# Two weighings of modulation tiles placed at other weight pairs of a two-layer diffusion backbone

## The chip, the cores and the metric

The kernel runs on one core of a Trainium2 chip. A core has TensorE (PE; its weight loads are listed apart as PEld), VectorE (DVE), ScalarE (ACT), GpSimd (POOL) and SyncE (SP, which here only issues DMAs). The metric is the device time of one execution in microseconds. Before the change it is 1568.32 us, the median of three runs (1568.27, 1568.32 and 1571.11).

## The reference

256 latent tokens and 256 context tokens of width 2048 go through two layers. Each layer normalises its rows, scales and shifts them, mixes the tokens, and adds the gated result back:

```
shift, scale, gate       = split(silu(c)     @ ada_w[i] + ada_b[i], 3)      # for the latent tokens
shift_c, scale_c, gate_c = split(silu(c_ctx) @ ada_w[i] + ada_b[i], 3)      # for the context tokens
h = rmsnorm(x, norm_w[i]) * (1 + scale) + shift
x = x + gate * mixer(h, hc)
```

The mixer of layer 0 is a bidirectional chunked gated linear attention (GLA) with 4 heads (keys of 256, values of 512); it projects `h` by `gla_w_in` to q, k, v and a gate g, and the result by `gla_w_out`. The mixer of layer 1 is a differential softmax attention with 8 heads, with `diff_w_in` and `diff_w_out`. The change touches only the work that computes the modulations, the product of `silu(c)` and `silu(c_ctx)` with `ada_w`.

## The kernel before, in words

**The weight stream.** All large projections are one stream of weight pairs. A chunk is 512 columns of a weight matrix and all its 2048 rows, cut into 8 pairs of 2 times 128 rows. Chunks are numbered: head h of the GLA has chunks 3h (queries and keys), 3h+1 (values) and 3h+2 (gate), the output projection of layer 0 is chunks 12 to 15 (`OUT0` is 12), then come the attention heads and the last projection. So the last GLA head has chunks 9, 10 and 11. Below, (10, 3) is pair 3 of chunk 10; pairs count from 0, so (12, 2) is the third pair of the first output chunk.

**One pair.** SP loads a pair into one of four slots of `w_raw` (line 510). ACT copies it to `w_hi` (`split`, line 667) once PE has finished the pair that had the slot, DVE takes the remainder to `w_lo` (`low`, line 1694), and PE multiplies high and low parts by high and low parts of the activations, three matmuls for each product (line 1194). ACT and DVE prepare pairs some three or four ahead of PE. Every engine runs its own list of instructions strictly in the order in which the kernel writes it.

**Weighings.** After the first modulations, which PE computes at the start, the other 8 halves of `ada_w` (1024 columns each) are computed behind the projections by DVE. A half has 16 tiles of 128 rows. Weighing one tile (`weigh`, lines 1716 and 1718) is two DVE instructions, one for `c` and one for `c_ctx`, each 128 x 1024 elements: the tile times one value per partition, added to an accumulator. There are 128 weighings. The table `WEIGH_AT`, made by `weigh_places` and `weigh_table`, says behind the `low` of which pair each one is done; it is written by hand as triples (chunk, pair, count), and the tiles are dealt out to these places in order. A move of a place therefore also renumbers the tiles between the old and the new place.

**The tile loads.** Two buffers hold tiles. SP issues the load of tile m at the pair where tile m-2 is weighed, behind the loads of weight pairs that stand there (`load_chunk`), and waits until tile m-2 has been weighed (line 490). DVE waits for the tile to land.

**The folds.** When all 16 tiles of a half are weighed, POOL writes the accumulator to DRAM and adds its 128 rows up by a chain of accumulating DMAs (`fold_half`, lines 633 to 646). For the first three halves the first of those additions waits until 8 tiles of the next half are weighed: for the third half (number 2) that is weighing 55. Halves 4 and 5 are summed by PE instead (line 1154).

**Around chunk 9 and 10.** In the last head, DVE does pairs (9, 4) to (9, 7), then (10, 0) to (10, 2), then moves the queries and keys of chunk 9 out of their PSUM banks (lines 1972 and 1974). PE, after chunk 9, does four small gate products (line 1365) and starts chunk 10 at line 1194, for which these banks have to be free.

**Around chunk 11 and 12.** Behind pair 6 of chunk 11 PE computes the last of four sets of scores (line 1369). DVE meanwhile does pairs (12, 0), (12, 1) and (12, 2), each followed by two remainders of activations (line 1952), and then, after the fourth set, copies and masks the scores into `at` (lines 2033 to 2044), ACT rounds them to `at_hi` (line 840), and DVE takes the remainder `at_lo` (line 2049). PE, after chunk 11, multiplies these by the values (`head_outputs`, lines 1422 to 1424); its first matmul waits for the first third of `at_lo`. Only then comes chunk 12. In the first three heads the places behind the next chunk's pair 3 come after `at_lo`, and none is at its pair 2.

Of the kernel before, what the change touches and what calls it, by code (L numbers as in the profile page):

```python
# [36 lines left out]
OUT0 = 3 * G_HEADS  # L37
# [10 lines left out]
def weigh_places():  # L48

    at_ = []  # L50
    for h in range(G_HEADS):
        c = 3 * h
        if h > 0:
            n = 1 if h < 3 else 2
            at_ += [(c, 5, n), (c, 6, n), (c, 7, n), (c + 1, 0, 1), (c + 1, 1, 1)]
        at_ += [(c + 1, 3, 1), (c + 1, 7, 2), (c + 2, 0, 1), (c + 2, 1, 1), (c + 2, 3, 1)]
        if h < G_HEADS - 1:
            at_ += [(c + 2, 6, 2 if h < 2 else 1), (c + 3, 0, 1)]
            at_ += [(c + 3, 1, 1)] if h < 2 else []
            at_ += [(c + 3, 3, 3)]  # L60
        if h == 0:
            at_ += [(c + 3, 4, 2), (c + 3, 5, 1)]
    at_ += [(OUT0, 3, 2), (OUT0, 5, 2), (OUT0, 6, 1), (OUT0, 7, 2)]
    for c in (OUT0 + 1, OUT0 + 2):
        at_ += [(c, 3, 1), (c, 4, 2), (c, 5, 2), (c, 6, 2)]
        if c == OUT0 + 1:
            at_ += [(c, 7, 2), (c + 1, 0, 1), (c + 1, 1, 1)]
    at_ += [(OUT0 + 2, 7, 1), (OUT0 + 3, 3, 2), (OUT0 + 3, 4, 1), (OUT0 + 3, 5, 2), (OUT0 + 3, 6, 1), (OUT0 + 3, 7, 2)]
    for h in range(1, A_HEADS - 1):
        c = DIFF + 2 * h  # L70
        at_ += [(c, 1, 1), (c, 7, 2), (c + 1, 0, 2), (c + 1, 1, 1)]
    return at_


def weigh_table():


    table = []
    for c, p, n in weigh_places():
        at_ = c * PAIRS + p  # L80
        for _ in range(n):
            m = len(table)
            if m < WEIGHS and not (m and m % NK == 0 and at_ < table[-1] + 2) and (m < 6 * NK or c > DIFF):
                table.append(at_)
    assert len(table) == WEIGHS and table[6 * NK - 1] <= (OUT0 + 3) * PAIRS + 7
    return table
# [2381 lines left out]
```

How the kernel before makes its waits and increments, by code:

```python
    def wait(self):  # L218
        self.eng.wait_ge(self.sem, self.n)
# [240 lines left out]
            def startup_quad(n):  # L460
                slot, _ = startup_slot(n)
                if 4 <= n < 7:
                    sp.wait_ge(ada_used, n - 3)
                elif 7 <= n < 11:
                    sp.wait_ge(xt_ok, NK)
                elif 11 <= n < 13:
                    sp.wait_ge(ada_used, n - 6)
                elif n >= 13:
                    sp.wait_ge(ada_used, n - 5)
                first, count, begin, _ = GROUPS[group_of(n)]
                i, cols = n - begin, slice(first * P, (first + count) * P)
                quad = quad_slot[slot] if count == 4 else quad_slot[slot].rearrange("p j (a n) -> p (j a) n", a=2)
                for k in range(8 // count):
                    sp.dma_start(quad[:, 2 * k:2 * k + 2], aw0[:, 8 // count * i + k, 0:2, cols])\
                        .then_inc(ada_in[slot], 16)
# [1 line left out]
            def modulation_tile(m):  # L481
                i, k = m // NK, m % NK
                layer, part = ((0, 2), (1, 0), (1, 1), (1, 2))[i // 2]
                if m < 2:
                    sp.wait_ge(ada_used, QUADS)
                else:
                    sp.wait_ge(weighed, m - 1)
                first = part * D + i % 2 * HALF_COLS
                sp.dma_start(ada_tile[:, m % 2], io["ada_w"][layer][k * P:(k + 1) * P, first:first + HALF_COLS])\
                    .then_inc(tile_in[m % 2], 16)
# [1187 lines left out]
        @block.vector  # L1679
# [222 lines left out]
            dve.wait_ge(const_in, CONSTS)
```

## Time and profile before

| | |
|---|---|
| time, median of three runs | 1568.32 us |
| span of the profiled execution | 1565.8 us |
| PE busy | 1537.5 us (98%) |
| DVE busy | 1159.0 us (74%) |
| ACT busy | 606.8 us (39%) |
| mean granted clock of TensorE | 0.996 |
| DMA, mean over the span | 179 GB/s |

The span runs from the first to the last instruction of the profiled execution. For that execution no other time was kept; the median of the runs lies 2.5 us over its span, and that is what lies around the instructions. Matmuls are pipelined: a busy row lists a matmul of 512 columns with 0.39 us, while the next one starts 0.23 us after it. In a timeline the bracket behind a row gives the time for which the engine stood idle ahead of it, and who ended the idle time.

### The profile page before, as it was taken

What the parts mean: (1) busy time and instruction counts of PE and PEld (TensorE: products, weight loads), DVE (VectorE), ACT (ScalarE), POOL (GpSimd) and SP (SyncE); (2) the same over time, 40 slices, a digit from 0 to 9 for tenths busy, and PEclk for the clock granted to TensorE, in tenths of its full rate; (3) what the DMA queues carried; (4) which work ended last, traced back from release to release, by engine and by line L of the source; (5) the groups of instructions that cost most, each with busy time, mean ns of one, the idle gap of its engine ahead of it and who ended that gap; (6) DMA issues with size and microseconds to landing.
All of it is one profiled execution on the core that took longest, in us unless ns stands there. A gap on an engine that the chain in (4) does not pass through costs nothing.

```text
span 1565.8 us, 19419 instructions
## 1 busy us (share of the span) xinstructions
PE 1537.5 (98%) x7554; PEld 1251.8 (80%) x7554; DVE 1159.0 (74%) x1795; ACT 606.8 (39%) x933; POOL 45.6 (3%) x67
## 2 busy tenths in 40 slices
PE   5999999999999999999999999999999999999998
PEld 3567888888888878888888788888888888888887
DVE  4544878887787789677887787768676868675865
ACT  4222434433354334543232444333443424343642
POOL 1000000001001001001000000000010000000000
PEclk9999999999999999999999999999999999999999
DMA  9996344654646376347786254545464454442554
GB/s 329 363 371 217 111 149 135 205 176 131 200 141 185 103 240 186 112 137 211 255 245 226 95 168 142 180 148 174 147 179 155 142 169 150 123 150 80 186 178 149
DMA packets 184960, 279.50 MB, mean 179 GB/s; under 512 B 17838, under 2 KB 116728, under 8 KB 183684
## 3 DMA queue, kind: packets, MB, share of 16 engines
q1 hardware_dynamic: 170576, 256.65, 51.0%
q0 software_dynamic: 3392, 10.53, 2.9%
q10 hardware_dynamic: 10900, 11.08, 2.4%
q8 instruction: 59, 0.97, 0.2%
q14 instruction: 33, 0.27, 0.1%
HBM read 270.87 MB, written 12.62 MB: 181 GB/s over the span
## 4 chain that ended last, share of the span: by engine, by line
PE 90%; DVE 4%; DMA 3%; SPq 1%; issue 1%; ACT 1%; ACTq 0%; DVEq 0%
PE bank L1194 71%; PE bank L1651 5%; DMA ada_w<-in_ada_w 3%; PE bank L1369 2%; DVE ada_w L1718 2%; PE bank L1131 2%; SPq L478 1%; PE bank L1279 1%; PE bank L1422 1%; PE bank L1280 1%; PE bank L1281 1%; PE bank L1424 1%; PE bank L1423 1%; PE bank L1603 1%; PE bank L1605 0%
## 5 line engine op out<-in xcount | busy, mean ns | idle before, releaser
L1194 PE MATMUL bank<-w_lo,acts_hi 128*128 128x512 f32 x1536 | 605.0, 394 | 2.1 <-DVE work L1972 1.6
L1194 PE MATMUL bank<-w_hi,acts_lo 128*128 128x512 f32 x1536 | 598.3, 390 | 0.0
L1194 PE MATMUL bank<-w_hi,acts_hi 128*128 128x512 f32 x1536 | 598.2, 389 | 0.0
L667 ACT ACTIVATE w_hi<-w_raw 128x1024 fp32r<-128x1024 f32 (+1 forms) x296 | 304.8, 1034 | 615.8 <-PE bank L1194 525.6
L1694 DVE TENSOR_TENSOR w_lo<-w_raw,w_hi 128x1024 fp32r<-128x1024 f32 (+1 forms) x296 | 350.0, 1192 | 163.7 <-ACT w_hi L667 163.2
L1194 PEld LDWEIGHTS bank<-w_lo,acts_hi 128*128 128x128 f32 x1536 | 288.3, 188 | 69.0 <-issue 6.4
L1194 PEld LDWEIGHTS bank<-w_hi,acts_lo 128*128 128x128 f32 x1536 | 288.3, 188 | 60.8
L1194 PEld LDWEIGHTS bank<-w_hi,acts_hi 128*128 128x128 f32 x1536 | 288.5, 188 | 57.2
L1718 DVE SCALAR_TENSOR_TENSOR ada_w<-ada_w,silu_p 128x1024 f32<-128x1024 f32 x210 | 261.5, 1280 | 38.4 <-DMA ada_w<-in_ada_w 35.2
L1194 PE MATMUL bank<-acts_hi,w_lo 128*128 128x512 f32 x208 | 84.1, 404 | 3.4 <-DVE acts_lo L1813 1.7
L1194 PE MATMUL bank<-acts_hi,w_hi 128*128 128x512 f32 x208 | 82.5, 397 | 0.0
L1194 PE MATMUL bank<-acts_lo,w_hi 128*128 128x512 f32 x208 | 82.3, 396 | 0.0
L1194 PEld LDWEIGHTS bank<-acts_hi,w_lo 128*128 128x128 f32 x208 | 39.9, 192 | 17.3 <-issue 9.3
L1651 PE MATMUL bank<-w_lo,acts_hi 128*128 128x512 f32 x124 | 48.8, 394 | 0.6 <-DVE w_lo L1694 0.6
L1651 PE MATMUL bank<-w_hi,acts_lo 128*128 128x512 f32 x124 | 48.3, 390 | 0.0
L1651 PE MATMUL bank<-w_hi,acts_hi 128*128 128x512 f32 x124 | 48.3, 389 | 0.0
L1194 PEld LDWEIGHTS bank<-acts_lo,w_hi 128*128 128x128 f32 x208 | 40.0, 192 | 8.7
L1194 PEld LDWEIGHTS bank<-acts_hi,w_hi 128*128 128x128 f32 x208 | 40.1, 193 | 8.0
L1369 PEld LDWEIGHTS bank<-work 128*64 128x64 f32 (+1 forms) x512 | 37.8, 150 | 4.9
L1369 PE MATMUL bank<-work 128*64 128x64 f32 (+2 forms) x512 | 40.7, 256 | 0.0
L758 ACT ACTIVATE work<-work 128x512 f32<-128x512 f32 x16 | 10.1, 633 | 70.4 <-DVE work L1922 70.4
L638 POOL DMA_DIRECT2D fold_dram<-fold_dram x36 | 28.3, 785 | 277.8 <-DVE ada_w L1718 151.2
(239 smaller groups left out, 1524.5 us busy)
## 6 DMA issues: line engine op xcount, KB each, us to landing
ada_w<-in_ada_w SPq DMA_DIRECT2D x144, 512.0 KB, 4.6
w_raw<-in_diff_w_in SPq DMA_DIRECT2D x256, 256.0 KB, 3.0
w_raw<-in_gla_w_in SPq DMA_DIRECT2D x64, 512.0 KB, 4.5
u<-in_ada_w SPq DMA_DIRECT2D x32, 512.0 KB, 9.5
w_raw<-in_gla_w_out SPq DMA_DIRECT2D x32, 512.0 KB, 4.8
w_raw<-in_diff_w_out SPq DMA_DIRECT2D x32, 512.0 KB, 4.8
w_raw<-in_gla_w_in SPq DMA_DIRECT2D x40, 256.0 KB, 3.7
w_raw<-in_gla_w_in SPq DMA_DIRECT2D x48, 128.0 KB, 3.5
```

Of the source, the lines that this page charges most:

```text
L478: sp.dma_start(quad[:, 2 * k:2 * k + 2], aw0[:, 8 // count * i + k, 0:2, cols])\
L638: pool.dma_start(rows[0:left], rows[left:2 * left], accum_op=ALU.add, max_dma_last_dim=4 * HALF_COLS).then_inc(fold, 16)
L667: act.activation(w_hi[:, s, :, 0:w], raw[:, s, :, 0:w], ACT.Copy).then_inc(w_hi_ok, 1)
L1131: last = pe.matmul(bank[6 + g % 2][row:row + 32, 0:count * P], silu_p[:, per * i + k, :], quad[:, 2 * k + m, :], start=(i == 0 and k < 2), ...
L1194: last = pe.matmul(bank[b][:], a, w, start=(k == 0 and i == 0), stop=(k == NK - 1 and i == 2))
L1279: pe.matmul(b[:], wl, hi[:, k, :], start=(k == 4 * g), stop=False)
L1280: pe.matmul(b[:], wh, hi[:, k, :], start=False, stop=False)
L1281: last = pe.matmul(b[:], wh, lo[:, k, :], start=False, stop=(k == 4 * g + 3))
L1369: return pe.matmul(out_, k_part, q_part, start=start, stop=True, skip_group_check=True)
L1651: last = pe.matmul(bank[b][:], a, w, start=(k == 0 and i == 0), stop=(k == NK - 1 and i == 2))
L1694: dve.tensor_tensor(w_lo[:, s, :, 0:w], raw[:, s, :, 0:w], w_hi[:, s, :, 0:w].bitcast(F32), ALU.subtract)\
L1718: last = dve.scalar_tensor_tensor(acc, ada_tile[:, m % 2], by, acc, ALU.mult, ALU.add)
```

## The change

Two places of one weighing each, behind (10, 0) and (10, 1), are taken out for the last head. One place of two weighings, behind (12, 2), is added.

```diff
@@ -52,7 +52,8 @@
         c = 3 * h
         if h > 0:
             n = 1 if h < 3 else 2
-            at_ += [(c, 5, n), (c, 6, n), (c, 7, n), (c + 1, 0, 1), (c + 1, 1, 1)]
+            at_ += [(c, 5, n), (c, 6, n), (c, 7, n)]
+            at_ += [(c + 1, 0, 1), (c + 1, 1, 1)] if h < 3 else []
         at_ += [(c + 1, 3, 1), (c + 1, 7, 2), (c + 2, 0, 1), (c + 2, 1, 1), (c + 2, 3, 1)]
@@ -60,7 +61,7 @@
-    at_ += [(OUT0, 3, 2), (OUT0, 5, 2), (OUT0, 6, 1), (OUT0, 7, 2)]
+    at_ += [(OUT0, 2, 2), (OUT0, 3, 2), (OUT0, 5, 2), (OUT0, 6, 1), (OUT0, 7, 2)]
```

By the table, weighings 54 to 61 move and no others:

| weighing | before | after |
|---|---|---|
| 54 | (10, 0) | (10, 3) |
| 55 | (10, 1) | (10, 7) |
| 56 | (10, 3) | (10, 7) |
| 57 | (10, 7) | (11, 0) |
| 58 | (10, 7) | (11, 1) |
| 59 | (11, 0) | (11, 3) |
| 60 | (11, 1) | (12, 2) |
| 61 | (11, 3) | (12, 2) |

The loads of tiles 56 to 63 move with them, each to the pair where the tile two before it is weighed. The number of weighings behind every pair other than (10, 0), (10, 1) and (12, 2) stays as it was.

## Rows read from the trace of the kernel before

**Rows 1.** the page: busy us of each engine; the chain that ended last.
```profile
PE 1537.5 (98%) x7554; PEld 1251.8 (80%) x7554; DVE 1159.0 (74%) x1795; ACT 606.8 (39%) x933; POOL 45.6 (3%) x67
...
PE 90%; DVE 4%; DMA 3%; SPq 1%; issue 1%; ACT 1%; ACTq 0%; DVEq 0%
```

**Rows 2.** who PE waited for: us in total, times, longest.
```profile
PE bank L1194 <- DVE work L1972: 1.6, 1, 1.6
```

**Rows 3.** timeline (start us, duration us, idle before): PE, end of chunk 9.
```profile
584.82 1.14 PE L1365 MATMUL bank<-gate_zT,gate_a 32*128 32x512 f32 x8
587.61 0.47 PE L1194 MATMUL bank<-w_lo,acts_hi 128*128 128x512 f32 x1 [1.65 <-DVE work L1972]
```

**Rows 4.** timeline: PE and DVE, same place of the head before.
```profile
443.42 1.14 PE L1365 MATMUL bank<-gate_zT,gate_a 32*128 32x512 f32 x8
444.49 0.50 PE L1194 MATMUL bank<-w_lo,acts_hi 128*128 128x512 f32 x1
...
442.17 1.37 DVE L1972 TENSOR_SCALAR work<-bank 128x512 f32<-128x512 f32 x2 [0.34 <-PE bank L1194]
```

**Rows 5.** timeline: DVE over the first pairs of chunk 10.
```profile
583.24 2.48 DVE L1718 SCALAR_TENSOR_TENSOR ada_w<-ada_w,silu_p 128x1024 f32<-128x1024 f32 x2
585.64 1.22 DVE L1694 TENSOR_TENSOR w_lo<-w_raw,w_hi 128x1024 fp32r<-128x1024 f32 x1
586.77 1.28 DVE L1972 TENSOR_SCALAR work<-bank 128x512 f32<-128x512 f32 x2
```

**Rows 6.** timeline: ACT, high part of chunk 10's third pair.
```profile
580.91 1.06 ACT L667 ACTIVATE w_hi<-w_raw 128x1024 fp32r<-128x1024 f32 x1 [2.54 <-PE bank L1194]
```

**Rows 7.** timeline: DVE, weighings in a row and what follows.
```profile
613.99 5.07 DVE L1718 SCALAR_TENSOR_TENSOR ada_w<-ada_w,silu_p 128x1024 f32<-128x1024 f32 x4
618.96 1.22 DVE L1694 TENSOR_TENSOR w_lo<-w_raw,w_hi 128x1024 fp32r<-128x1024 f32 x1
```

**Rows 8.** timeline: DVE, last head's scores and first output pairs.
```profile
660.78 0.69 DVE L1918 TENSOR_TENSOR work<-work 128x512 f32<-128x512 f32 x1 [5.46 <-PE bank L1369]
...
679.95 1.29 DVE L1952 TENSOR_TENSOR acts_lo<-u,acts_hi 128x512 fp32r<-128x512 f32 x2
681.27 0.42 DVE L2033 COPY work<-bank 128x256 f32<-128x256 f32 x1
...
684.38 1.90 DVE L2049 TENSOR_TENSOR at_lo<-work,at_hi 128x512 fp32r<-128x512 f32 x3
```

**Rows 9.** timeline: PEld where the last head's outputs begin.
```profile
685.19 0.19 PEld L1422 LDWEIGHTS bank<-v_lo,at_hi 128*128 128x128 f32 x1 [0.29 <-issue]
```

**Rows 10.** timeline: DVE ahead of the same outputs, head before.
```profile
535.18 0.96 DVE L1694 TENSOR_TENSOR w_lo<-w_raw,w_hi 128x768 fp32r<-128x768 f32 x1 [2.31 <-ACT w_hi L667]
536.64 0.42 DVE L2033 COPY work<-bank 128x256 f32<-128x256 f32 x1 [0.51 <-PE bank L1369]
```

**Rows 11.** stretches: us, busy of PE, PEld, DVE, ACT, POOL; clock, DMA.
```profile
34.50:44.50 10.00, 8.32 (x44) 5.98 (x44) 6.66 (x13) 2.95 (x5) 0.00 (x0) 0.50 1.10 353
79.00:79.50 0.50, 0.50 (x2) 0.37 (x2) 0.50 (x2) 0.33 (x1) 0.00 (x0) 0.50 1.05 381
585.00:590.00 5.00, 3.35 (x19) 2.16 (x19) 5.00 (x8) 1.68 (x2) 0.85 (x1) 1.00 0.90 252
700.00:820.00 120.00, 120.00 (x557) 98.82 (x556) 92.13 (x88) 33.83 (x50) 6.31 (x8) 1.00 0.77 235
```

**Rows 12.** timeline: PE around the fall of the clock.
```profile
78.64 0.70 PE L1194 MATMUL bank<-acts_hi,w_lo 128*128 128x512 f32 x1 [1.73 <-DVE acts_lo L1813]
...
82.11 0.41 PE L1194 MATMUL bank<-acts_lo,w_hi 128*128 128x512 f32 x1
```

**Rows 13.** landing of the tile loads; DVE and PE at chunk 11's start.
```profile
DMA to landing us min/median/max: 3.5/4.4/8.1
...
635.31 0.35 DVE L1939 TENSOR_SCALAR work<-work,g_tot 128x256 f32<-128x256 f32 x1
...
639.26 2.54 PE L1369 MATMUL bank<-work 128*128 128x256 f32 x32
```

## The prediction

> **What bounds the kernel now.** I read the page first. PE is busy 98% of the span and carries 90% of the chain that ended last [rows 1], so a change elsewhere moves the time only where PE waits for it. The second view is the list of what PE waited for. Behind the start-up it holds very little; one entry concerns the place of the change, a single wait of 1.6 us for DVE at line 1972 [rows 2]. The third is PE's timeline around it: after the gate products of chunk 9, PE starts chunk 10 only at 587.61, having stood idle for 1.65 us [rows 3]. The same step one head earlier has no such wait, 444.49 following 443.42 [rows 4]. The fourth is DVE's timeline at both ends of the move. What the reader is to see there is that DVE is late for PE at the old place by a little, and exactly on time for PE at the new one.
>
> **Removed at (10, 0) and (10, 1).** Each weighing takes DVE 2.48 us; the second one starts at 583.24, the pair (10, 2) follows at 585.64, and the move out of the banks, for which PE waits, at 586.77 [rows 5]. Without the two, DVE could begin (10, 2) at 585.64 - 2 x 2.48 = 580.7, but ACT delivers its high part only at 580.91 + 1.06 = 581.97 [rows 6]. DVE is then through it at about 581.97 + 1.22 = 583.2. What is late next is chunk 9 itself: one head earlier DVE stood ready, waited 0.34 us for PE, and began line 1972 1.25 us before PE's gate products (442.17 against 443.42) [rows 4]. Here that would be 584.82 - 1.25 = 583.6, later than 583.2, so this place becomes like the one of the head before. From the gate products to the first matmul of the next chunk is 587.61 - 584.82 = 2.79 us here [rows 3] and 444.49 - 443.42 = 1.07 us there [rows 4]. The gain is 2.79 - 1.07 = 1.72 us. Its bounds are 0 (something else holds the banks) and 1.72 (PE has no more to give); I take 1.72, since the other head shows it.
>
> **Added at (12, 2).** Two weighings are four DVE instructions. Four in a row hold DVE up by 618.96 - 613.99 = 4.97 us [rows 7]. They stand between the low part of (12, 2), which ends where line 1952 starts at 679.95, and everything that the last head's outputs need: two remainders, the copies and masks from 681.27 on, `at_lo` from 684.38 on [rows 8]. DVE has no idle time among these rows; its last wait for PE is far ahead, at 660.78, after 5.46 us of idling [rows 8]. From there the work is tied to PE's progress, so it moves with PE and no room comes from PE's earlier start. And PE has no slack either: the first third of `at_lo` ends near 684.38 + 0.68 = 685.06 (a third of 1.90 us, and some overlap), and PE's weight load for the outputs comes at 685.19, after a small hole of 0.29 us [rows 9]. So all 4.97 us fall on PE as one wait ahead of line 1422. The bounds: one head earlier DVE idled 2.31 us and 0.51 us ahead of the same copies [rows 10]; with that room the cost would be 4.97 - 2.82 = 2.15 us. The upper end is 4.97 plus what a late tile would add; the landing takes 4.4 us in the median and 8.1 at most [rows 13], but tiles 60 and 61 are ordered at (11, 1) and (11, 3), seven and more pairs ahead. I take 4.97.
>
> Queued behind the two on DVE are the scores' copies, on ACT the rounding of them (`at_hi`), pair (12, 3) and the evacuation of the gate chunk; all of these start later by what PE starts later, and PE needs the evacuated banks only after the outputs. The two weighings behind (12, 3) come after `at_lo` as before, and their tiles 62 and 63 are now ordered when weighings 60 and 61 are done. For tile 62 that is near 679.95 - 1.72 + 2.48 = 680.7, and `at_lo` alone begins at 684.38 - 1.72 + 4.97 = 687.6, so it has 6.9 us and more to land, where the median is 4.4 [rows 13]; tile 63 has as much. SP waits there for these weighings ahead of the load of (12, 7), which has to wait for (12, 3) anyway.
>
> **Moved without a price.** The loads of tiles 56 to 61 follow their weighings with the same distances as before; SP passes no weight pair that it does not pass now. POOL's additions for half 2 wait for weighing 55 and so begin at (10, 7), just as tile 57 is loaded. If that load slipped from the median to the worst, 8.1 - 4.4 = 3.7 us [rows 13], DVE would be through the second set of score operands at 635.66 + 3.7 at most, about when PE comes to them at 639.26 [rows 13]; both are 1.7 us earlier after the change. I cost it at 0, with at most 0.5 us if the cover runs out. The fold's end is needed only when half 3 is folded, behind (12, 3).
>
> **The clock.** A wait of 5 us is longer than any that PE has after its start-up. What waits do to the clock is to be seen at the start: after a wait of 1.73 us among small matmuls the granted clock was 0.50 [rows 11], the lower level, 1.2 GHz, from 78.64 to about 82.11 [rows 12]. In these 3.47 us at half speed up to 1.7 us are lost. From 34.5 to 44.5 it stayed at 0.50 for 10 us [rows 11], up to 5.0 us lost. The wait of 1.65 us in dense work at 587 left it at 1.00 [rows 11]. Ours is three times as long. I take one short fall, 1.7 us; the bounds are 0 and 5.0. The Trainium skill, TensorE: Matmul & The Clock Gate, section "HAM oscillation — how this bites in real kernels", says that a long enough wait throttles PE again, and that what comes next starts at half rate. By that rule the fall comes here; by the dense row at 587 alone it would not. The rows of the start agree with the rule.
>
> Nothing behind takes the loss back: from 700 to 820 PE is busy for all of 120 us [rows 11].
>
> **The sum.** -1.72 + 4.97 + 1.7 = +4.95 us. The span goes from 1565.8 to 1570.7, and with the 2.5 us that lie between span and median the time from 1568.32 to 1573.3.
>
> **The rivals.**
> The stall comes but the clock holds: -1.72 + 4.97 = +3.25, 1571.6 us. For it speaks the dense row at 587; against it the length of the wait.
> The other side: the two weighings are hidden ahead of the copies, and only the old wait goes, -1.72, 1566.6 us. It needs DVE to stand idle for 4.97 us between (12, 2) and line 2033, where the trace shows none; it beats the kernel before from an idle time of 3.25 us on. The 2.82 us one head earlier would not do: 2.15 - 1.72 = +0.4 us, no change.
> The banks of chunk 9 come free no earlier, since another pair or its load holds DVE: no gain, 4.97 + 1.7 = +6.7, 1575.0 us. Against it stands the head before.
> The clock falls for long, as at 34.5: 3.25 + 5.0 = +8.3, 1576.6 us. At the start it had stretches with little work on both sides; here PE is dense at once.
>
> **How the numbers follow.** Forecast 0.60, clock holds 0.18, other side 0.08, no gain 0.07, long fall 0.04, none of these 0.03. A measurement of this kernel tells a change from none at about 0.2%, 3.1 us. The forecast, no gain and the long fall are slower by more, 0.71; the case of 3.25 us lies at the bound and gives about half, and with the rest this makes slower 0.80, same 0.13, faster 0.07. The range reaches down below the clock's holding and up past the case without gain: 1570.8 to 1575.6. It leaves out the other side and the long fall.
>
> **What would show it.** PE starts chunk 10 about 1.1 us after the gate products, with no wait for line 1972. Ahead of line 1422 stands a wait of about 5 us for `at_lo`, and in the stretch behind it a granted clock below 1.00, with first matmuls listed near 0.7 us [rows 12] in place of 0.39. DVE shows four weighing instructions in a row between (12, 2) and line 1952. A PE wait at line 1422 much under 4 us, or one still standing at line 1972, would make the prediction wrong in that term; a clock at 1.00 behind the wait takes away the third.

## The result, and the profile after

The changed kernel takes 1574.18 us (median of six runs, 1573.11 to 1575.71), the kernel before 1568.74 us in the same comparison (six runs, 1567.48 to 1571.11). The ratio is 1.003, with a 95% interval of 1.0020 to 1.0041: slower by 5.4 us, and by 0.2% at the lower end of the interval. The profiled execution took 1575.45 us; its span is 1573.6 us, with 1.9 us around it. A second comparison gave 1575.13 against 1568.55 us, ratio 1.0045 (1.0033 to 1.0057).

All line numbers behind the edit are one higher than before: line 1422 is now 1423, 1972 is 1973, and so on.

The page of the changed kernel, answering to [rows 1]:

```profile
PE 1540.7 (98%) x7554; PEld 1254.0 (80%) x7554; DVE 1159.2 (74%) x1795; ACT 606.0 (39%) x933; POOL 45.7 (3%) x67
...
PE 88%; DVE 5%; SPq 2%; DMA 2%; ACT 1%; issue 1%; ACTq 0%; DVEq 0%
```

It tells little: PE's busy time went up by 3.2 us in a span longer by 7.8. The view that tells is the list of what PE waited for (us in total, times, longest), answering to [rows 2]:

```profile
PE bank L1219 <- DMA work<-in_norm_w: 10.9, 1, 10.9
PE bank L1423 <- DVE at_lo L2050: 4.9, 1, 4.9
...
PE bank L1195 <- ACT work L826: 0.6, 1, 0.6
```

The wait for line 1972 is gone. One of 4.9 us for `at_lo` has come, nearly half as long as the wait for the first input, and a small one for ACT at line 826. PE's timeline shows where they are; its first rows answer to [rows 3], the middle of it to [rows 13], the rest to [rows 9]:

```profile
587.67 1.14 PE L1366 MATMUL bank<-gate_zT,gate_a 32*128 32x512 f32 x8
588.74 0.50 PE L1195 MATMUL bank<-w_lo,acts_hi 128*128 128x512 f32 x1
...
635.77 0.47 PE L1195 MATMUL bank<-w_lo,acts_hi 128*128 128x512 f32 x1 [0.61 <-ACT work L826]
...
641.34 2.54 PE L1370 MATMUL bank<-work 128*128 128x256 f32 x32
...
687.01 0.39 PE L1195 MATMUL bank<-w_hi,acts_lo 128*128 128x512 f32 x1
692.26 0.76 PE L1423 MATMUL bank<-v_lo,at_hi 128*128 128x512 f32 x1 [4.86 <-DVE at_lo L2050]
692.82 0.63 PE L1424 MATMUL bank<-v_hi,at_hi 128*128 128x512 f32 x1
...
695.38 0.46 PE L1424 MATMUL bank<-v_hi,at_hi 128*128 128x512 f32 x1
695.69 0.40 PE L1425 MATMUL bank<-v_hi,at_lo 128*128 128x512 f32 x1
...
702.07 0.39 PE L1195 MATMUL bank<-w_lo,acts_hi 128*128 128x512 f32 x1
```

Chunk 10 starts 1.07 us behind the gate products, as one head earlier. At 635.77, where chunk 11 begins, PE stood idle for 0.61 us. The last matmul of chunk 11 starts at 687.01 and the first of the outputs at 692.26, where 0.23 us would be the usual distance. The next ones are listed with 0.63 us each; from 695.69 on the length is back at 0.40. DVE's timeline gives the reasons, answering to [rows 5] and [rows 8]:

```profile
584.85 1.23 DVE L1695 TENSOR_TENSOR w_lo<-w_raw,w_hi 128x1024 fp32r<-128x1024 f32 x1 [1.73 <-ACT w_hi L668]
586.42 1.37 DVE L1973 TENSOR_SCALAR work<-bank 128x512 f32<-128x512 f32 x2 [0.34 <-PE bank L1195]
...
621.41 2.48 DVE L1719 SCALAR_TENSOR_TENSOR ada_w<-ada_w,silu_p 128x1024 f32<-128x1024 f32 x2 [0.87 <-DMA ada_w<-in_ada_w]
...
626.90 2.48 DVE L1719 SCALAR_TENSOR_TENSOR ada_w<-ada_w,silu_p 128x1024 f32<-128x1024 f32 x2 [1.88 <-DMA ada_w<-in_ada_w]
...
682.03 5.06 DVE L1719 SCALAR_TENSOR_TENSOR ada_w<-ada_w,silu_p 128x1024 f32<-128x1024 f32 x4
687.00 1.28 DVE L1953 TENSOR_TENSOR acts_lo<-u,acts_hi 128x512 fp32r<-128x512 f32 x2
688.32 0.42 DVE L2034 COPY work<-bank 128x256 f32<-128x256 f32 x1
...
691.42 1.90 DVE L2050 TENSOR_TENSOR at_lo<-work,at_hi 128x512 fp32r<-128x512 f32 x3
```

The reader is to see three things. Ahead of line 1973 DVE now waits for ACT and then for PE itself (0.34 us, the same as in [rows 4]). At 621.41 and 626.90 it waits for tiles, 0.87 and 1.88 us, where before there was one wait of 0.73 us at (11, 0) and none at (11, 1), as two rows of the kernel before show:

```profile
620.92 2.48 DVE L1718 SCALAR_TENSOR_TENSOR ada_w<-ada_w,silu_p 128x1024 f32<-128x1024 f32 x2 [0.73 <-DMA ada_w<-in_ada_w]
...
624.45 2.48 DVE L1718 SCALAR_TENSOR_TENSOR ada_w<-ada_w,silu_p 128x1024 f32<-128x1024 f32 x2
```

And from 682.03 on the four added instructions hold up the remainder, the copies and `at_lo` by 4.97 us (687.00 - 682.03), with no idle time among them.

The clock, in stretches of the changed kernel (us, busy of PE, PEld, DVE, ACT, POOL, granted clock, DMA share, GB/s), answering to [rows 11]:

```profile
690.00:692.00 2.00, 0.00 (x0) 0.00 (x0) 1.91 (x7) 1.24 (x3) 0.00 (x0) 1.00 0.13 51
692.00:692.50 0.50, 0.24 (x1) 0.27 (x2) 0.50 (x2) 0.50 (x2) 0.00 (x0) 0.62 0.00 0
693.00:695.00 2.00, 2.00 (x7) 1.52 (x6) 1.91 (x3) 1.97 (x3) 0.00 (x0) 0.50 0.00 0
695.50:696.00 0.50, 0.50 (x4) 0.41 (x3) 0.50 (x2) 0.50 (x2) 0.00 (x0) 0.97 0.29 106
```

It fell at about 692.1, near the end of the wait, and came back at 695.5.

Put together from PE's timelines of both kernels, in us:

| stretch | before | changed | difference |
|---|---|---|---|
| start to the gate products behind chunk 9 | 584.82 | 587.67 | +2.85 |
| gate products to the start of chunk 10 | 2.79 | 1.07 | -1.72 |
| start of chunk 10 to the second set of scores | 51.65 | 52.60 | +0.95 |
| second set of scores to the first output matmul | 45.96 | 50.92 | +4.96 |
| first output matmul to the start of chunk 12 | 8.24 | 9.81 | +1.57 |
| start of chunk 12 to the end | 872.34 | 871.53 | -0.81 |
| span | 1565.8 | 1573.6 | +7.8 |

The four middle rows are the places of the change: +5.76 us. The first and the last are taken up below.

### The profile page after: what moved, and what is told of

Read it like the earlier page. It is cut to its first block, busy times and chain, and to the rows that moved or that the text cites. A ratio compares the mean times of both kernels' runs of the same rounds, so it can differ in the third digit from the quotient of the medians.

```text
span 1573.6 us, 19419 instructions
## 1 busy us (share of the span) xinstructions
PE 1540.7 (98%) x7554; PEld 1254.0 (80%) x7554; DVE 1159.2 (74%) x1795; ACT 606.0 (39%) x933; POOL 45.7 (3%) x67
## 4 chain that ended last, share of the span: by engine, by line
PE 88%; DVE 5%; SPq 2%; DMA 2%; ACT 1%; issue 1%; ACTq 0%; DVEq 0%
PE bank L1195 71%; PE bank L1652 4%; PE bank L1370 2%; SPq L479 2%; PE bank L1132 1%; DMA ada_w<-in_ada_w 1%; DVE w_lo L1695 1%; DVE ada_w L1719 1%; DMA u<-in_ada_w 1%; PE bank L1423 1%; PE bank L1425 1%; PE bank L1424 1%; PE bank L1280 1%; PE bank L1281 1%; PE bank L1282 1%
```

## The experiments

All were timed in five rounds beside the kernel before, whose median was 1569.51 us beside experiments 1 to 4, 1568.55 beside 5 to 8 and 1567.86 beside 9 to 11. Each ratio is to the kernel before that ran beside it; the ratios on record are not the quotients of the medians, and differ from them by up to 0.0006, some 0.9 us.

**1. The wait alone.** The kernel before, with the place at (12, 3) moved to (12, 2):

```diff
-    at_ += [(OUT0, 3, 2), (OUT0, 5, 2), ...
+    at_ += [(OUT0, 2, 2), (OUT0, 5, 2), ...
```

> The kernel before with only the place at (12, 3) moved to (12, 2): the two weighings at (10, 0) and (10, 1) stay, and POOL's additions of half 2 stay where they were. Theory (DVE is serial ahead of the last head's outputs, and the clock falls behind the wait): a PE wait of about 4.9 us at line 1422, a granted clock of 0.50 for some 3 us behind it, the wait of 1.65 us at line 1972 still there: 4.97 + 1.6 = +6.6 us on the kernel before, 1575.3 us; no new wait at the start of chunk 11. Rival (the change loses its time by the displaced tile loads and the fold, not by DVE's order): near +0, since neither is displaced here beyond two tiles.

Measured: 1574.95 us, ratio 1.0036 (1.0023 to 1.0049). Its PE waits:

```profile
PE bank L1422 <- DVE at_lo L2049: 4.9, 1, 4.9
...
PE bank L1194 <- DVE work L1972: 1.8, 1, 1.8
```

Both waits are there, 4.9 us at the outputs and 1.8 us at line 1972, and none at line 825. The clock was at 0.50 for 6.5 us:

```profile
689.50:696.00 6.50, 5.89 (x14) 4.66 (x15) 2.90 (x4) 6.44 (x10) 0.89 (x1) 0.50 0.57 180
```

The place in DVE's order alone makes the kernel slower, in time by as much as the whole change does (1.0036 against 1.0030 and, in experiment 8, 1.0045). That it keeps the old wait at line 1972, which the changed kernel lost, can't be told in these times. The rival is out.

**2. The gain alone.** The changed kernel with the added weighings behind (12, 3):

```diff
-    at_ += [(OUT0, 2, 2), (OUT0, 3, 2), (OUT0, 5, 2), ...
+    at_ += [(OUT0, 3, 4), (OUT0, 5, 2), ...
```

> The changed kernel with the two added weighings behind (12, 3), after the low parts of the scores, in place of (12, 2). Theory: no wait at line 1422, no fall of the clock, the wait at line 1972 gone (-1.7), the small wait at the start of chunk 11 as in the changed kernel (+0.9): -0.8 us on the kernel before, 1567.9 us, and 5.7 us below the changed kernel. Rival (four weighings in a row with tiles that land only 4.4 us after each is ordered hold up DVE until PE's transposes behind (12, 3) wait for it): a new PE wait there, some +3 us.

Measured: 1568.12 us, ratio 0.9988 (0.9979 to 0.9998). No wait at the outputs and none at line 1973; one remains at the start of chunk 11:

```profile
PE bank L1195 <- ACT work L826: 0.4, 1, 0.4
```

Four weighings in a row behind `at_lo` cost nothing that PE sees. So it is not the number of weighings in chunk 12 but their place ahead of the scores' copies.

**3. One weighing of the two at (12, 2).**

```diff
-    at_ += [(OUT0, 2, 2), (OUT0, 3, 2), (OUT0, 5, 2), ...
+    at_ += [(OUT0, 2, 1), (OUT0, 3, 3), (OUT0, 5, 2), ...
```

> The changed kernel with one of the two weighings at (12, 2) and the other behind (12, 3). Theory of a serial DVE: the wait at line 1422 is 4.97 / 2 = 2.5 us shorter, some 2.4 us. If the clock falls after a wait of that length too, the kernel is 2.5 us faster than the changed one (1571.7 us); if it holds, as behind the 1.65 us wait of the kernel before, 2.5 + 1.6 = 4.1 us faster (1570.1 us). I expect the second in most runs.

Measured: 1570.69 us, ratio 1.0008 (1.0000 to 1.0017). PE's timeline, and the stretch behind the wait:

```profile
688.05 0.47 PE L1423 MATMUL bank<-v_lo,at_hi 128*128 128x512 f32 x1 [2.29 <-DVE at_lo L2050]
```

```profile
688.00:697.00 9.00, 8.95 (x39) 7.43 (x40) 7.20 (x7) 8.35 (x15) 0.00 (x0) 1.00 0.44 126
```

The wait is 2.29 us, about half, and the clock held at 1.00. The price of a weighing here is its own length.

**4. PE kept busy.** The changed kernel with matmuls whose product nobody uses:

```diff
                 pe.wait_ge(d2_ok, h + 1)
+                if h == G_HEADS - 1:
+                    for _ in range(20):
+                        pe.matmul(bank[7][:], v_lo[:, 0, 0:P], v_hi[:, 0], start=True, stop=True)
```

> The changed kernel with 20 further matmuls of 512 columns into bank 7 ahead of the last head's outputs; their product is overwritten and used nowhere. They take 20 x 0.227 = 4.5 us of the 4.9 us for which PE waits there. Theory (the clock falls because PE is idle, and the fall costs time of its own): the outputs begin at the same time, the granted clock behind it stays 1.00, and the kernel is 1.6 us faster than the changed one, 1572.6 us. Rival (the fall of the clock costs nothing, since ACT or DVE set the pace behind the wait): no difference to the changed kernel.

Measured: 1571.83 us, ratio 1.0017 (1.0008 to 1.0026). PE's first output matmul, and a stretch of 15 us around it:

```profile
691.36 0.50 PE L1426 MATMUL bank<-v_lo,at_hi 128*128 128x512 f32 x1 [0.24 <-DVE at_lo L2053]
```

```profile
685.00:700.00 15.00, 14.76 (x65) 11.89 (x65) 13.48 (x24) 9.46 (x17) 0.47 (x1) 1.00 0.49 146
```

The outputs begin about as late as in the changed kernel (50.84 us behind the second set of scores, against 50.92), yet the clock stays at 1.00 and they take 8.29 us and not 9.81. More than one profile says so: the mean granted clock of a whole execution was 0.9971 over the twelve executions of this kernel (0.995 to 0.998), and 0.9940 over the eleven of the changed one (0.992 to 0.996). In time the interval lies below that of experiment 8 (1.0033 to 1.0057) and just overlaps that of the first comparison (1.0020 to 1.0041). So work that is of no use makes the kernel faster, by about the price of the clock: 1571.83 us is also near the 1571.6 that the prediction gave for a wait with the clock held. The rival is out.

**5. POOL's additions early.** The changed kernel, with

```diff
                 if i < 3:
-                    pool.wait_ge(weighed, NK * (i + 1) + 8)
+                    pool.wait_ge(weighed, NK * (i + 1) + (8 if i < 2 else 6))
```

> The changed kernel, but POOL's additions of half 2 wait for 6 weighings of the next half instead of 8, so that they start at (9, 7) and not at (10, 7). Theory (the additions slow the tile loads at (11, 0) and (11, 1), DVE comes later to the second score set, ACT behind it later to the evacuation of the value banks, and PE waits for that at the start of chunk 11): that wait is gone, DVE's wait for the tile at (11, 1) is under 1 us, and the kernel is 0.9 us faster than the changed one. Rival (the wait there comes from the renumbered tiles themselves): it stays, no difference.

Measured: 1573.71 us, ratio 1.0038 (1.0026 to 1.0050), 1.4 us below the changed kernel timed beside it, with wide overlap. DVE's only wait for a tile between 600 and 640 us:

```profile
620.81 2.48 DVE L1719 SCALAR_TENSOR_TENSOR ada_w<-ada_w,silu_p 128x1024 f32<-128x1024 f32 x2 [0.77 <-DMA ada_w<-in_ada_w]
```

From the start of chunk 10 to the second set of scores it takes 51.70 us, without the 0.9.

**6. Gain and early additions together.** Experiments 2 and 5 in one kernel.

> The kernel with the two added weighings behind (12, 3), and the additions of half 2 started at (9, 7) as well. Theory: both small waits are gone, -1.7 us on the kernel before and 0.6 to 0.9 us below the kernel with the late additions: 1567.5 us. It should be the fastest of all. Rival: the additions collide at (9, 7) as much, and it equals the kernel with the late additions.

Measured: 1566.78 us, ratio 0.9994 (0.9985 to 1.0003). In its profile both small waits are gone (1.07 and 51.70 us), but the time can't be told from the kernel before.

**7. The additions late, nothing else.** The kernel before with `10` in place of `6` in the edit of experiment 5.

> The kernel before, but the additions of half 2 wait for 10 weighings of the next half, so that they start at (10, 7) as in the changed kernel; no weighing moves. Theory (additions slow the tile loads): a PE wait of 0.5 to 1.4 us at the start of chunk 11, +0.9 us on the kernel before. Rival (renumbered tiles): no such wait, no difference.

Measured: 1570.53 us, ratio 1.0011 (1.0001 to 1.0020). DVE at (11, 0) and (11, 1), then PE at the start of chunk 11:

```profile
624.77 2.48 DVE L1718 SCALAR_TENSOR_TENSOR ada_w<-ada_w,silu_p 128x1024 f32<-128x1024 f32 x2 [1.10 <-DMA ada_w<-in_ada_w]
...
629.41 2.48 DVE L1718 SCALAR_TENSOR_TENSOR ada_w<-ada_w,silu_p 128x1024 f32<-128x1024 f32 x2 [1.03 <-DMA ada_w<-in_ada_w]
```

```profile
638.28 0.47 PE L1194 MATMUL bank<-w_lo,acts_hi 128*128 128x512 f32 x1 [0.77 <-ACT work L825]
```

With no weighing moved, the tiles are late by 1.10 and 1.03 us and PE's wait for ACT is there, 0.77 us. The place of the additions makes it, not the new numbers of the tiles. In time the difference is at the edge of what can be told.

**8. The changed kernel again.**

> The changed kernel again, as the second look at its two less certain terms. Theory: a wait of 4.9 us at line 1423 in every execution and a fall of the clock behind it, of 3 us or more; a small wait at the start of chunk 11; the time at +5 us on the kernel before. Rival (the 2.85 us by which the profiled run was late at the end of chunk 9 belong to the change): the start-up is late here again by 2 to 3 us.

Measured: 1575.13 us, ratio 1.0045 (1.0033 to 1.0057). The wait at the outputs was 4.88 us, the one at the start of chunk 11 0.39 us; the outputs took 10.64 us. Here too the start was late, by 3.5 us; the part on why the prediction was right says what that is worth.

**9. Half of the wait filled.** Experiment 4 with 10 matmuls.

> The changed kernel with 10 further matmuls (2.3 us) ahead of the last head's outputs, so that PE's idle time there is cut from 4.9 to 2.6 us while the outputs begin at the same time; their product is used nowhere. Theory (it is the length of the idle time that brings the clock down, and 2.3 us did not): granted clock 1.00 behind it, 8.3 us from the first output matmul to the first of chunk 12, against 9.8 to 11.2 us with the whole wait; some 2 us below the changed kernel, 1572.0 us, equal to the kernel with 20 matmuls. Rival (any wait of over 2.5 us brings it down): 9.8 us or more there, no difference to the changed kernel.

Measured: 1573.85 us, ratio 1.0037 (1.0024 to 1.0049). PE's first output matmul, and three stretches behind it:

```profile
690.57 0.50 PE L1426 MATMUL bank<-v_lo,at_hi 128*128 128x512 f32 x1 [2.50 <-DVE at_lo L2053]
```

```profile
690.50:691.50 1.00, 0.93 (x4) 0.79 (x5) 1.00 (x3) 1.00 (x2) 0.00 (x0) 1.00 0.03 8
691.50:692.00 0.50, 0.50 (x3) 0.40 (x2) 0.41 (x2) 0.48 (x2) 0.00 (x0) 0.52 0.00 0
692.00:694.00 2.00, 2.00 (x6) 1.52 (x6) 2.00 (x2) 1.99 (x3) 0.00 (x0) 0.50 0.00 0
```

This missed. The idle time was 2.50 us, hardly more than the 2.29 of experiment 3, and the clock fell; the outputs took 9.90 us. It fell at about 691.5, when PE had been back at work for nearly 1 us: the output matmuls up to there still followed each other at full speed. So the length of the wait by itself need not be what decides between experiments 3 and 9, which also differ in the matmuls of no use. It stays open, and each rests on one profile. The ratio goes with the fall: 1.0037 (from 1.0024), as in the changed kernel, and not 1.0017 (up to 1.0026) as with 20 matmuls.

**10 and 11. Experiments 2 and 6 again, beside each other.**

> The kernel with the two added weighings behind (12, 3) again, beside the one with early additions, for the question whether either beats the kernel before. Theory: -1.7 + 0.8 = -0.9 us on the kernel before, ratio 0.9994, at the edge of what can be measured.

> The kernel with the two added weighings behind (12, 3) and the additions of half 2 started at (9, 7), again. Theory: -1.7 us on the kernel before, ratio 0.9989, 0.8 us below the one with late additions in the same call. Rival: no difference between the two.

Measured: 1568.39 us, ratio 0.9997 (0.9987 to 1.0007), and 1567.39 us, ratio 0.9997 (0.9988 to 1.0006). Both beat the changed kernel; neither can be told from the kernel before, nor from each other. The 0.9988 of experiment 2 did not come again.

The five stretches of the table in every profile, in us, with the place of the gate products in the first column:

| kernel | gate products at | to chunk 10 | to scores 2 | to outputs | to chunk 12 | to the end |
|---|---|---|---|---|---|---|
| before | 584.82 | 2.79 | 51.65 | 45.96 | 8.24 | 872.34 |
| changed | 587.67 | 1.07 | 52.60 | 50.92 | 9.81 | 871.53 |
| 1, the wait alone | 584.58 | 2.95 | 51.65 | 50.93 | 11.16 | 871.63 |
| 2, the gain alone | 586.76 | 1.07 | 52.43 | 45.96 | 8.24 | 871.64 |
| 3, one weighing | 586.10 | 1.07 | 52.53 | 48.35 | 8.28 | 873.17 |
| 4, PE busy | 587.75 | 1.08 | 51.69 | 50.84 | 8.29 | 872.05 |
| 5, additions early | 587.19 | 1.07 | 51.70 | 50.93 | 11.16 | 872.35 |
| 6, gain, additions early | 584.82 | 1.07 | 51.70 | 45.96 | 8.28 | 872.17 |
| 7, additions late | 588.49 | 2.61 | 52.75 | 45.95 | 8.29 | 872.31 |
| 8, changed again | 588.31 | 1.07 | 52.37 | 50.94 | 10.64 | 871.57 |
| 9, half busy | 586.83 | 1.07 | 51.84 | 50.83 | 9.90 | 871.63 |
| 10, as 2 | 585.67 | 1.07 | 53.23 | 45.96 | 8.28 | 872.49 |
| 11, as 6 | 587.51 | 1.07 | 51.70 | 45.96 | 8.28 | 873.38 |

## Why the prediction was right

**Removed at (10, 0) and (10, 1): -1.72 us forecast, -1.72 measured.** Every kernel without the two weighings has 1.07 or 1.08 us between the gate products and chunk 10, the three with them have 2.61 to 2.95. This gain is read from the stretches alone. No time shows it: the four comparisons of kernels that have it without the new wait (experiments 2, 6, 10 and 11) gave 0.9988 to 0.9997, and only the first, which did not come again, is clear of 1. The order of the causes was right too: DVE was through pair (10, 2) in time and then waited for PE.

**Added at (12, 2): +4.97 forecast, +4.96 measured.** It is 45.96 us to the outputs without weighings there, 48.35 with one, 50.92 to 50.94 with two (50.83 and 50.84 where PE is given matmuls of no use). The first costs 2.39 us and the second 2.57 to 2.59, so each costs about its full length of 2.48, since DVE had no idle time to hide it in and PE no slack.

**The clock: +1.7 forecast, +1.57 in the profile after.** The mechanism is shown by experiment 4: outputs as late, with a busy PE, and no fall. Its size varies: the four profiles with the whole wait (changed, 1, 5 and 8) lost 1.57, 2.92, 2.92 and 2.40 us, 2.45 in the mean, all within the bounds of 0 and 5.0 that the start gave. So the term was too small by some 0.8 us for a typical execution, and that it met the profile after within 0.13 was luck. The rule of the Trainium skill (TensorE: Matmul & The Clock Gate, section "HAM oscillation — how this bites in real kernels") holds here in what it says of the consequence: in all four profiles what followed the wait began at 0.50. Experiment 9 is the exception: there the work behind the wait began at 1.00, and the fall came 1 us later.

**Moved without a price: 0 forecast, +0.95 measured.** This is the step that failed, by a term and not by the sum. The collision was named, and tile 57 as the one that would be late. It was late in experiments 2 and 10 (waits of 2.67 and 3.49 us); in the profile after it was hardly later than the tile at (11, 0) before (0.87 against 0.73 us), and the late one was the next, tile 58, at (11, 1). What was wrong is the cover, and with it the 0.5 us that the prediction allowed at most. I took PE's arrival at the second set of scores for the next thing that depends on DVE there. But ACT has work of its own queued behind that set: pair (11, 2), and the evacuation of the value banks at line 826, for which PE waits at the start of chunk 11, 5.5 us earlier. ACT and PE of the kernel before, then ACT after the change:

```profile
631.64 1.05 ACT L667 ACTIVATE w_hi<-w_raw 128x1024 fp32r<-128x1024 f32 x1
632.60 2.03 ACT L825 ACTIVATE work<-bank 128x512 f32<-128x512 f32 x4
...
633.82 0.39 PE L1194 MATMUL bank<-w_lo,acts_hi 128*128 128x512 f32 x1
```

```profile
634.11 1.04 ACT L668 ACTIVATE w_hi<-w_raw 128x1024 fp32r<-128x1024 f32 x1
635.05 2.03 ACT L826 ACTIVATE work<-bank 128x512 f32<-128x512 f32 x4
```

Counted from the start of chunk 10, the evacuation begins at 632.60 - 587.61 = 44.99 us before and at 635.05 - 588.74 = 46.31 us after, 1.32 us later. PE began chunk 11 1.22 us behind it before (633.82) and 0.72 us behind it after (635.77), so the slack was about half a microsecond. POOL's rows of the changed kernel show what the tiles ran into:

```profile
617.31 0.85 POOL L639 DMA_DIRECT2D fold_dram<-fold_dram  x1 [60.11 <-DVE ada_w L1719]
625.24 0.80 POOL L639 DMA_DIRECT2D fold_dram<-fold_dram  x1 [7.08 <-DMA fold_dram<-fold_dram]
```

How long tiles took to land can be read directly, for the four loads ordered between 600 and 630 us, in the kernel before and in the changed one:

```profile
DMA to landing us min/median/max: 4.2/4.5/4.7
```

```profile
DMA to landing us min/median/max: 3.8/5.0/7.5
```

The longest was 6.0 to 7.5 us in each of the eight profiles with the additions at (10, 7), and 4.4 to 5.3 in each of the five with them earlier. So loads that run beside the additions land later, and that is the cause; how much of it reaches PE differs. Of the eight profiles with the additions at (10, 7), five (changed, 2, 3, 7 and 8) lost 0.7 to 1.1 us against the 51.65 of the kernel before, experiment 10 lost 1.58, and experiments 4 and 9 lost 0.04 and 0.19. Which tile is the late one, and by how much, differs from one profile to the next; what decides it stays open. The five with the additions earlier (before, 1, 5, 6 and 11) have 51.65 or 51.70.

**The sum.** Forecast +4.95 us; the places of the change measured +5.76 in the profiles and the medians differ by 5.44. The forecast of 1573.3 us is 0.9 below the median; 0.4 of this is the kernel before, which had 1568.74 in the comparison and not 1568.32, and 0.5 is the sum. That it came so near is in part luck. The two terms that were too small, the late tiles and the clock, are short by some 0.8 us each in the mean of the profiles, and the medians of the first comparison show 0.5 of these 1.6 us; in the second comparison the changed kernel was 6.6 us above the kernel before. Nor do the stretches of one profile add up to the medians closely: in experiment 1 they give +8.05 us, and the medians 5.44.

**What does not belong to the change.** The 2.85 us at the start: up to the gate products, experiments 1 and 7 do the same work in the same order as the kernel before, and the three have 584.58, 588.49 and 584.82; the ten others have 584.82 to 588.31. The start-up alone spreads by 3.9 us, more than any term but the large one, and what spreads it stays open. That the change adds a little to it can't be excluded from so few profiles. It is why single spans say little here, and why the stretches were compared. The -0.81 us at the end is within the 871.5 to 873.4 that all kernels show.

**The other side** is out: between the pair and the copies DVE has no idle time in the profile after, and the wait came at full length.

## What to carry to other kernels

Background work that is dealt out to an in-order engine costs nothing only where that engine is ahead of the one that bounds the kernel. Before a place is chosen, read back from the next instruction that the bounding engine waits for: if the chain of work up to it has no idle time, everything put into it comes out at full length, and here, for the longer wait, with the clock's share on top: in the profiles 2.5 us of weighing cost 2.4 us and 5 us cost 6.5 to 7.9. When work is moved, look also at what its count triggers: here a wait for the number of weighings moved a chain of DMAs onto other loads.

## What the runs showed of the hardware

The clock's fall was not in proportion to the wait. Idle times of 4.9 us lost 1.6 to 2.9 us, one of 2.50 us lost 1.7 (9.90 against 8.24), those of 2.29 and 1.65 us nothing. It fell at different points of the same wait: at 692.1 in the profile after, at its very end, and at 689.5 in experiment 1, 0.6 us before its end, there staying at 0.50 until past 696. In experiment 9 it fell only 1 us after the wait of 2.50 us had ended, with PE at work. With 4.5 us of the idle time filled with matmuls of no use the kernel was 2.7 us above the kernel before, in place of 4.7 to 7.1 (ratios 1.0017 against 1.0030 and 1.0045).

A chain of DMAs that add in DRAM delayed the loads beside it: of loads of 512 KB the slowest landed after 6.0 to 7.5 us with the chain beside them, and after 4.4 to 5.3 without.
